# Transposing normalised tiles: by DMA on SyncE's queue in place of TensorE and ScalarE

## What was changed

The step that evacuated the transposed tile on ScalarE is dropped. The step `tr` moves from TensorE's program to SyncE's: one transposing DMA per tile, from `xnb` straight to its place, with one semaphore for each of the two `xnb` slots. Readers wait for that semaphore, and so does VectorE before it writes a slot of `xnb` again. PSUM bank 7 becomes an ordinary bank; the attention's own transposes stay on TensorE.

```diff
 def norm_back(i):
-    return [("tr", i), ("tre", i)]
+    return [("tr", i)]
...
+        def transposed(i):
+
+            s, value = tr_value[i]
+            return s_tr[s], value
...
-        banks = [ps(f"bank{i}", [128, 512], F32) for i in range(7)]
-        bank_tr = ps("bank_tr", [128, KC, 128], BF16)
-        tr32 = bank_tr[:].rearrange("p a b -> p (a b)").bitcast(F32)
-        bank = [t[:] for t in banks] + [tr32]
+        banks = [ps(f"bank{i}", [128, 512], F32) for i in range(8)]
+        bank = [t[:] for t in banks]
...
+                elif kind == "tr":
+                    which, b, t = k
+                    e.wait_ge(*at("xn", k))
+                    if which == "1" and b:
+                        e.wait_ge(*at("mm", ("wo", b - 1, NT - 1, 1)))
+                    elif which == "2":
+                        e.wait_ge(*at("mm", ("gate", "xa", b, 7, 3)))
+                    elif which == "m":
+                        e.wait_ge(*at("mm", ("proj", "fox", b, 7, 3)))
+                    s, value = tr_value[k]
+                    nc.sync.dma_start_transpose(out=norm_dst(k), in_=xnbs[place[("xn", k)]][:]).then_inc(s_tr[s], 16)
...
                         elif what in ("fg", "fu"):
-                            e.wait_ge(*at("tre", ("2", k[1], k[2] * 8 + k[4] * 4 + 3)))
+                            e.wait_ge(*transposed(("2", k[1], k[2] * 8 + k[4] * 4 + 3)))
...
-                elif kind == "tr":
-                    e.wait_ge(s_ident, 1)
-                    e.wait_ge(*at("xn", k))
-                    xn = xnbs[place[("xn", k)]]
-                    for kc in range(KC):
-                        m = nc.tensor.transpose(out=bank_tr[:, kc, :], in_=xn[:, kc * 128:(kc + 1) * 128],
-                                                identity=ident_bf[:])
-                    m.then_inc(sem["tr"], 1)
...
-                elif kind == "tre":
-                    which, b, t = k
-                    e.wait_ge(*at("tr", k))
...
-                    act(out=norm_dst(k), in_=bank_tr[:], func=AF.Copy).then_inc(sem["tre"], 1)
```

More of the change, by code:

```diff
@@ L450, in build_program @@
             take(step, "bank", next_of(*ring), ("rln", k))
-        elif kind == "tr":
-            take(step, "bank", TR, ("tre", k))
         elif kind == "wf" and k[1] == 0:
@@ L508, in build_program @@
             take(step, "u", k[2] % 2, ("tap0", k))
+    tr_value = {}
+    tr_count = [0] * 2
+    for kind, k in steps:
+        if kind == "tr":
+            s = place[("xn", k)]
+            tr_count[s] += 16
+            tr_value[k] = (s, tr_count[s])
     xt_value, yt_value = {}, {}
@@ L537, in semaphore @@
             return es.enter_context(nc.semaphore(name))
-        sem = {kind: semaphore("s_" + kind) for kind in per_kind if kind not in ("part", "xload", "yload", "x1st", "ost")}
+        sem = {kind: semaphore("s_" + kind) for kind in per_kind if kind not in ("part", "xload", "yload", "x1st", "ost", "tr")}
+        s_tr = [semaphore(f"dtr{i}") for i in range(2)]
         s_w = {p: semaphore(f"dw{p[0]}{p[1]}") for ps_ in W_PLACES for p in ps_}
@@ L725, in sync_program @@
                 e.wait_ge(s_y[s], yt_count[s])
+            for s in range(2):
+                e.wait_ge(s_tr[s], tr_count[s])
         def pool_program(e):
@@ L815, in tensor_program @@
                         if what == "v":
-                            e.wait_ge(*at("tre", ("1", k[1], k[2])))
+                            e.wait_ge(*transposed(("1", k[1], k[2])))
                         elif what == "proj":
@@ L826, in tensor_program @@
                         elif what in ("mk", "mv"):
-                            e.wait_ge(*at("tre", ("m", k[1], 1)))
+                            e.wait_ge(*transposed(("m", k[1], 1)))
                         elif what == "wo":
@@ L869, in tensor_program @@
                     e.wait_ge(s_wf, 16)
-                    e.wait_ge(*at("tre", ("1", b, t)))
+                    e.wait_ge(*transposed(("1", b, t)))
                     group(bank[4][:, t * 8:(t + 1) * 8],
@@ L1109, in vector_program @@
                     if free:
-                        e.wait_ge(*at(*free))
+                        e.wait_ge(*transposed(free[1]))
                     if which == "2":
```

## What the kernel has to compute

```python
def rms_norm(x, g):
    xf = x.astype(jnp.float32)
    y = xf * lax.rsqrt(jnp.mean(xf * xf, axis=-1, keepdims=True) + EPS)
    return (y * g.astype(jnp.float32)).astype(x.dtype)

h = rms_norm(x, norm1_g[l])
z = h @ w_in[l]
(cb, cc, cv, fq, fk, fv, xq, ga, gb, gc, ff) = split_cols(z)
...
mem_n = rms_norm(mem, mem_norm_g[l])
y_xa = memory_cross_attention(xq.reshape(b, s, XA_HEADS, XA_HEAD_DIM), mem_n,
                              w_mem_kv[l], xa_q_g[l], xa_k_g[l])
merged = (jax.nn.sigmoid(ga) * (y_conv @ w_br_conv[l])
          + jax.nn.sigmoid(gb) * (y_fox @ w_br_fox[l])
          + jax.nn.sigmoid(gc) * (y_xa @ w_br_xa[l]))
x = x + merged @ w_o[l]
h2 = rms_norm(x, norm2_g[l])
gu = h2 @ w_ffn_in[l]
x = x + (jax.nn.silu(gu[..., :D_FF]) * gu[..., D_FF:]) @ w_ffn_out[l]
```

## The kernel as it stood

| | |
|---|---|
| time, median of 3 runs | 3093.41 us (3089.56 to 3094.59) |
| profiled execution: time; span of the slowest core | 3083.43 us; 3081.9 us |
| TensorE busy | 2943.9 us (96%) |
| ScalarE busy | 1302.5 us (42%) |
| VectorE busy | 1024.4 us (33%) |
| chain of waits: TensorE, DMA, ScalarE | 90%, 5%, 2% |

### Profiler output for the unedited kernel

One profiled execution on the slowest core, in us unless ns is written; L12 is line 12 of the kernel. 1 busy time (PEld: TensorE's weight loads), 2 busy tenths in 40 slices (PEclk: granted clock), 3 DMA queues, 4 the chain that ended last, 5 costly groups with the idle time before them and its releaser, 6 DMA issues.

```text
span 3081.9 us, 46958 instructions; the slowest of 8 cores (3063.9 to 3081.9 us)
## 1 busy us (share of the span) xinstructions
PE 2943.9 (96%) x16450; PEld 1436.6 (47%) x16450; DVE 1024.4 (33%) x1722; ACT 1302.5 (42%) x2214; POOL 222.6 (7%) x269
## 2 busy tenths in 40 slices
PE   6999999999999899989989999989999998999999
PEld 3555555444444444444434555554444444444444
DVE  3444444233334322122113444441333443221111
ACT  5677776132641432145205777761336414330110
POOL 0000000001001011011000000000010010110110
PEclk9999999999999999999989999999999999999999
DMA  8431221356223977696543211112452228676953
GB/s 169 69 32 18 22 22 10 39 72 73 28 28 37 203 106 118 149 162 112 120 89 42 35 15 22 22 14 36 69 76 28 28 34 206 104 119 140 123 74 105
DMA packets 271537, 228.83 MB, mean 74 GB/s; under 512 B 9258, under 2 KB 241360, under 8 KB 271312
## 3 DMA queue, kind: packets, MB, share of 16 engines
q0 software_dynamic: 236688, 136.35, 36.2%
q1 hardware_dynamic: 33696, 89.14, 8.9%
q10 hardware_dynamic: 928, 0.35, 0.1%
HBM read 328.59 MB, written 33.55 MB: 118 GB/s over the span
## 4 chain that ended last, share of the span: by engine, by line
PE 90%; DMA 5%; ACT 2%; issue 2%; DVE 1%; POOL 0%; SPq 0%; ACTq 0%; DVEq 0%; POOLq 0%
PE bank L837 71%; PE bank_tr L837 6%; PE bank L914 4%; PE bank L897 4%; PE bank L750 3%; DMA xt<-x 2%; DMA W<-w_in 1%; PE bank_tr L864 1%; DMA W<-w_ffn_out 1%; PE bank_tr L750 1%; ACT pb L1052 1%; DMA out<-xt 1%; PE bank L922 0%; PE bank L901 0%; DVE R L1202 0%
## 5 line engine op out<-in xcount | busy, mean ns | idle before, releaser
L837 PE MATMUL bank<-R,W 128*128 128x512 bf16 x4424 | 1045.1, 380 | 19.3 <-ACT tmp L1092 12.0
L837 PEld LDWEIGHTS bank<-R,W 128*128 128x128 bf16 x4424 | 426.1, 98 | 512.2 <-issue 32.1
L1052 ACT ACTIVATE pb<-bank,bias_all,key_scale 128x512 bf16<-128x512 f32 (+3 forms) x640 | 445.1, 712 | 183.8 <-PE bank L897 110.9
L837 PE MATMUL bank<-VYC,W 128*128 128x512 bf16 (+1 forms) x1600 | 364.0, 371 | 0.0
L837 PE MATMUL bank<-R,VYC 128*128 128x512 bf16 x1472 | 329.7, 379 | 2.3 <-ACT tmp L1092 2.3
L1058 ACT ACTIVATE tmp<-bank 128x512 f32<-128x512 f32 x192 | 114.6, 597 | 461.9 <-PE bank L837 461.7
L1092 ACT ACTIVATE tmp<-bank 128x512 f32<-128x512 f32 x176 | 104.7, 597 | 458.5 <-PE bank L837 458.2
L837 PE MATMUL bank<-W,R 128*128 128x512 bf16 x1024 | 243.1, 393 | 45.0 <-DMA W<-w_in 24.1
L1315 DVE TENSOR_TENSOR VYC<-bank,tmp 128x512 bf16<-128x512 f32 x176 | 121.7, 692 | 479.5 <-PE bank L837 395.5
L914 PE MATMUL bank<-VYC,pb 128*128 128x129 bf16 x2176 | 227.5, 220 | 15.6 <-ACT pb L1052 14.0
L837 PEld LDWEIGHTS bank<-VYC,W 128*128 128x128 bf16 x1600 | 156.9, 98 | 177.8 <-issue 1.9
(11 more groups left out here) (124 smaller groups left out, 2547.4 us busy)
## 6 DMA issues: line engine op xcount, KB each, us to landing
xt<-x SPq DMA_DIRECT2D x64, 512.0 KB, 7.1
W<-w_in POOLq DMA_DIRECT2D x64, 512.0 KB, 9.2
VYC<-w_ffn_in POOLq DMA_DIRECT2D x46, 512.0 KB, 12.3
W<-w_ffn_in POOLq DMA_DIRECT2D x42, 512.0 KB, 11.5
out<-xt SPq DMA_DIRECT2D x32, 512.0 KB, 7.3
Q<-out SPq DMA_DIRECT2D x64, 256.0 KB, 3.6
out<-Q SPq DMA_DIRECT2D x64, 256.0 KB, 2.8
W<-w_ffn_out POOLq DMA_DIRECT2D x22, 512.0 KB, 7.4
```

Source lines behind the costliest of these rows:

```text
L837: m = nc.tensor.matmul(out, lhsT=l, rhs=r, start=(i == 0), stop=(i == len(pairs) - 1))
L1052: act(out=pbs[place[step]][:, c0:512], in_=bank[place[("qk", k)]][:, c0:512], func=AF.Exp, scale=key_scales(h, j // 4)[:, j % 4:j % 4 + 1] ...
```

## Forecast, written ahead of the run

The prediction took TensorE to bound the kernel almost everywhere, with DMA engines full in the first 60 us. It summed 3093 - 36 + 18 + 45 = 3120 us, range 3055 to 3235 us.

## Measured

Run time went up by 0.68%.

The changed kernel took 3115.77 us (median of 4 runs, 3107.13 to 3143.54) beside 3091.48 us for the kernel before (also of 4). The ratio is 1.0068, 95% interval 1.0054 to 1.0081, so the change made the kernel slower by 0.5 to 0.8%, some 21 us.

The account below looks back on a forecast made before the run.

Parts of the forecast that it names:

- the two places of the loss: The first 60 us and the output projections of both sequences, where added transfers would not hide: 18 us and 45 us.
- 36 us of TensorE's work come off almost whole: Outside the first 60 us, transposes lie between matmuls that TensorE has waiting; nearly all 36 us should come off.
- 4.5 us of the DMA engines per tile: Everywhere: each transposing 256 KB transfer was estimated to hold all sixteen engines 4.5 us, hidden in most stretches.
- 18 us in the start, on full DMA engines: First 60 us, DMA engines at 0.98: eight tiles would add 36 us, of which half, 18 us, was counted.
- 45 us in the output projections, from transfers on a crowded queue: Both output projections: ten tiles of 4.5 us per sequence, 90 us, half counted; loads, stores and transposes share one queue.
- The wait for the last transpose: After the output projection, the feed-forward part must also wait for the last transpose to land; no separate size given.
- The other side: Transposing transfers cheap as plain ones; crowded places lose a few us, TensorE's 36 us come off: about 3062 us; faster 0.31.

## Review

### Why the prediction was right

The prediction said 3120 us, slower; 3115.77 us was measured. The direction and the two places of the loss were right. That the number was so near was luck. The sum took 36 us away for TensorE's lighter work and added 18 us in the start and 45 us in the output projections, 27 us in all. Measured by stage, about 2 us came off, and 10 us and 13 us were added, 21 us in all. All three terms were too large, and their errors cancelled.

- **The main cause.** Of the 21 us lost, 12.5 us lie in the two output projections and 10.3 us in the start (up to the last value tile of sequence 0); the rest nets to about nothing. In the output projections the added transfers are the cause. The sixteen DMA engines are busy there before the change (mean busy share 1.05 on core 0; overlapping packets count twice). Transposes of the same size, added to the old kernel with nobody waiting for them, lengthened these stages by 6.3 and 6.8 us, the change by 6.5 and 6.0 us; with the second norm back on TensorE the second projection took 57.9 us against 57.5 us before (the first 61.4 us against 59.1 us). Whether a transpose costs there more by the engines' time or by holding SyncE's queue while it is issued was not parted. In the start the order on SyncE's queue is the cause: with each x load issued ahead of the transpose two tiles earlier, and nothing else changed, the stage fell from 107.3 to 97.4 us, 97.0 us before.
- **36 us of TensorE's work come off almost whole: mis-sized.** With no transposes of normalised tiles at all, on any engine, the kernel was only 0.66% (0.44 to 0.88%) faster, about 20 us, and 4.9 us of that lay in the start, where the prediction had counted nothing. A busy TensorE was taken for a limiting one. In the rest of the feed-forward part of sequence 0 (first to last residual addition) 10 us of transposes went and 2.3 us came off; TensorE then waited for residual additions (4.0 to 10.1 us on the eight cores, none before). In the output projections nothing came off (59.1 to 59.2 us, 57.5 to 58.0 us): TensorE waits there for residual additions, and these for x loads, with and without transposes.
- **4.5 us of the DMA engines per tile: mis-sized.** The packets took some 2.5 us per tile. They are small, about 250 bytes, as the prediction feared, but it put the price nearly twice too high.
- **18 us in the start, on full DMA engines: mis-sized, and mostly another mechanism.** It was 10.3 us, and most of it was the order of issue: a transpose that waits for its norm held up the next load of x. The trace of before could not show this, though the order of the steps in the changed kernel could. The transfers themselves cost time too: the old kernel with the traffic added, its x loads ahead, took 100.0 us there, 3 us more than before.
- **45 us in the output projections, from transfers on a crowded queue: right place and right source, wrong size.** It was 12.5 us. The prediction counted ten tiles of 4.5 us for each projection and half of that as length. Eight transposes fall into each; at 2.5 us they are 20 us of engine time, and about a third of it became length. Its row, 1000 to 1090 us with a share of 0.88, also holds some 36 us of the stage behind; in the projection alone the share was 1.05.
- **The wait for the last transpose** was foreseen: it took 3.4 us in one piece on core 0 and 5.1 us on core 5 in the gate and up stage of sequence 0 (first SiLU to first residual addition of the feed-forward part). Without any transposes the two gate and up stages were 3.3 and 5.3 us shorter than before, and 4.1 and 6.8 us shorter than in the changed kernel. The wait ate most of what TensorE gained there.
- **The other side** (a transposing transfer as cheap as a plain one, 3062 us) did not come about: it landed after 6.5 us in the median, the plain 256 KB load after 3.3 us. Even without any transposes of these tiles the kernel took 3072 us.

The granted clock fell as well. On the slowest cores TensorE's busy time fell by 16.1 us, not by the 42.6 us of the transposes, and the mean granted clock of the eight cores fell from about 0.992 to 0.986 (0.989 without any transposes; 1.00 is full speed). It is low in stretches with waits between matmuls: 0.94 in the output projection of core 0 before, 0.89 after, 1.00 where matmuls follow each other. How much of the time that accounts for was not measured apart.

### What to carry to other kernels

Moving work from a busy engine to the DMA engines can pay only in stages where that engine is what the others wait for and the DMA engines have room; count each stage by itself, and ask what the engine will wait for once it is relieved. On an in-order queue, put transfers whose inputs are ready ahead of those that wait for a result: here that alone was worth 10 us in one stage. The output projections, with a DMA share of 1.05 before, paid 6.3 and 6.8 us for traffic that nobody waited for; the stages behind the first of them, with shares of 0.71 and 0.67, paid nothing for the same traffic.

### What the hardware showed

A transposing DMA kept SyncE's sequencer for 1.2 us at the least and 1.6 us in the median (core 5), and for 7.8 us at the most (core 0, the second transpose of the start), where a plain store of 512 KB took 0.34 us to issue. The 17.84 MB of all 68 held the sixteen engines for 171.4 us by difference, 104 GB/s of engine time, while the plain transfers of the same queue moved 89.14 MB in 274.3 us, 325 GB/s. The Trainium skill, Advanced Engine Details and Errata, section "X-Bar Transpose (TRN2)", says that "TRN2 transpose DMAs are as fast as regular DMAs". The traces here do not agree for tiles of 128 x 1024 in bf16 from SBUF to SBUF: about a third of the rate, in packets of about 250 bytes. The plain transfers compared go between memory and SBUF; none from SBUF to SBUF was run.
